# Layer C of a two-layer trunk: key-norm reciprocal from GpSimd to ScalarE, and matmuls, evictions and gate activations of the DeltaNet set-up in another order

## The edit

1. `inv_k`, the reciprocal of the key norms, is no longer a power on GpSimd but exp(-0.5 ln(ss)) on ScalarE, behind the logarithm that was there. Both now stand behind the SiLU of chunks 16 to 19, and `head_scalars` on VectorE waits for them ahead of chunk 23 instead of chunk 22; the diagonals of tile 0 are made there too, ahead of chunk 23's convolution.
2. All eight steps of gate piece 6 for tile 0 stand ahead of the decay broadcasts, and their SiLU stands ahead of the exponentials.
3. In both tiles the flips of v to token-major stand ahead of the k k^T products. In tile 0 all the sample's tokens, scalars, decay and q/k flips stand ahead of them too.
4. In tile 1 six of the eight parts of tile 0's output projection stand ahead of k k^T, and one behind each half.
5. The clearing of `state1` and the waits for stores and loads move ahead of the loop on VectorE.

```diff
--- before.py
+++ after.py
@@ -290,7 +290,7 @@
 ...
                  "list_ready", "blocks_ready", "sq_ready", "state_done",
-                 "hn_out", "tail_rows_clear", "router_w", "blank", "masked", "conv_used", "out_ready", "small_ready", "rows_diag", "rows_wide", "hss_act", "y_done", "gates_ready", "out_taken", "inv_ready"]
+                 "hn_out", "tail_rows_clear", "router_w", "blank", "masked", "conv_used", "out_ready", "small_ready", "rows_diag", "rows_wide", "hss_act", "y_done", "gates_ready", "out_taken"]
         E = {n: ev(n) for n in names}
         state_in = ev("state_in")
         S = {n: ev(f"sample_{n}") for n in ("qk", "ss", "rs", "operands", "scores", "y", "yT")}
@@ -665,20 +665,26 @@
                         L0.close(mm(bank[:, 0:16], ident[:, P - 1:P].to_broadcast([P, P]), bcum[:, 0:16]))
                     if c >= 9 and c % 4 == 1:
                         head_sums((c - 9) // 4)
-                gates = project_gates(0, 6, range(6), None)
+                project_gates(0, 6, range(KT), None)
                 n = P
                 for t in range(2):
                     c = COL[t]
                     for f in range(2):
                         row_broadcast(n, L0, src=(tmp, Sm)[f])
-                    if not t:
-                        project_gates(0, 6, range(6, KT), gates)
                     to_tokens_c(t, (2, 3))
                     if t:
-                        for k in range(4):
+                        to_tokens_c(t, (4, 5))
+                        extra_free.append((L1.full.sem, L1.full.made))
+                        for k in range(6):
                             output_part(0, k)
                     else:
                         sample_tokens(0)
+                        E["z_ready"].wait(pe)
+                        sample_tokens(1)
+                        sample_scalars()
+                        to_tokens_c(t, (4, 5))
+                        sample_decay()
+                        sample_flip_qk()
                     gates = None
                     for f in range(2):
                         bank = L0.open(pe)
@@ -687,16 +693,8 @@
                             last = mm(bank[:n, h * P:h * P + n], k_, k_)
                         L0.close(last)
                         if t:
-                            for k in (4 + 2 * f, 5 + 2 * f):
-                                output_part(0, k)
+                            output_part(0, 6 + f)
                         else:
-                            if f:
-                                sample_decay()
-                                sample_flip_qk()
-                            else:
-                                E["z_ready"].wait(pe)
-                                sample_tokens(1)
-                                sample_scalars()
                             gates = project_gates(0, 7, range(4 * f, 4 * f + 4), gates)
                         E["a_ready"].wait(pe)
                         bank = L1.open(pe)
@@ -705,9 +703,6 @@
                         L1.close(last)
                     if not t:
                         sample_scores()
-                    to_tokens_c(t, (4, 5))
-                    if t:
-                        extra_free.append((L1.full.sem, L1.full.made))
                     block_scores(t)
                     for lv in range(4):
                         if t:
@@ -1281,9 +1276,6 @@
                             projected(c, L1)
                             if p == 5:
                                 E["conv_raw"].mark(act.nop())
-                            if c == 21:
-                                E["exp_in"].wait(act)
-                                do(nc.scalar.activation(ss_log, ss_eps, ACT.Ln), E["exp_out"])
                         if p < 5:
                             E["conv_raw"].mark(act.nop())
                     if 1 <= p < 6:
@@ -1296,6 +1288,10 @@
                                 E["sq_used"].wait(act)
                             do(nc.scalar.activation(squared, zT[:, 4 * q:4 * q + 4, PAD:PAD + 2 * P], ACT.Square),
                                E["sq_ready"])
+                E["exp_in"].wait(act)
+                do(nc.scalar.activation(ss_log, ss_eps, ACT.Ln))
+                do(nc.scalar.activation(half2(inv_k), half2(ss_log)[:, :, 8:16], ACT.Exp, scale=-0.5))
+                E["exp_out"].mark(act.nop())
                 for j in range(4):
                     E["conv_done"].wait(act)
                     do(nc.scalar.activation(zT[:, 20 + j, PAD:COLS], convbuf[1][:, j, :], ACT.Silu),
@@ -1303,6 +1299,8 @@
                 E["z_ready"].mark(act.nop())
                 n = P
                 for t in range(2):
+                    if t == 0:
+                        take_gates(t, 6)
                     for f in range(2):
                         E["masked"].wait(act)
                         for h in range(4):
@@ -1321,22 +1319,19 @@
                                 do(ins, S["ss"])
                             else:
                                 order["act"].mark(ins)
+                    bank = L1.take(act)
+                    do(nc.scalar.copy(TM[:n, 20:24, :], heads4(bank[:n, :])), L1.taken)
+                    E["tm_act"].mark(act.nop())
+                    if t == 0:
+                        E["ein_ready"].wait(act, 2)
+                        do(nc.scalar.activation(c_eout, c_ein, ACT.Exp))
+                        do(nc.scalar.activation(s_eout, s_ein, ACT.Exp), E["eout_ready"])
+                        E["masked"].wait(act)
+                        do(nc.scalar.activation(s_gam, s_gam, ACT.Exp), E["p_ready"])
                     for f in range(2):
                         bank = L1.take(act)
                         do(nc.scalar.copy(AT[f][:n, :, :n], heads4(bank[:n, :])[:, :, :n]), L1.taken)
                         E["at_ready"].mark(act.nop())
-                        if t == 0 and f == 0:
-                            E["ein_ready"].wait(act, 2)
-                            do(nc.scalar.activation(c_eout, c_ein, ACT.Exp))
-                            do(nc.scalar.activation(s_eout, s_ein, ACT.Exp), E["eout_ready"])
-                    if t == 0:
-                        E["masked"].wait(act)
-                        do(nc.scalar.activation(s_gam, s_gam, ACT.Exp), E["p_ready"])
-                    bank = L1.take(act)
-                    do(nc.scalar.copy(TM[:n, 20:24, :], heads4(bank[:n, :])), L1.taken)
-                    E["tm_act"].mark(act.nop())
-                    if t == 0:
-                        take_gates(t, 6)
                     take_gates(t, 7 - t)
                     if t == 0:
                         for f in range(2):
@@ -1765,13 +1760,14 @@
                 E["conv_used"].wait(dve)
                 n = P
                 for ch in range(20, 24):
-                    if ch == 21:
+                    if ch == 22:
                         bank = side.take(dve)
                         ts(ss_eps, bank[:, 0:32], EPS, op0=ALU.add, event=side.taken)
                         signal(E["exp_in"])
-                    if ch == 22:
+                    if ch == 23:
                         E["exp_out"].wait(dve)
                         head_scalars(a3)
+                        diags_of(a3, 0)
                     E["conv_raw"].wait(dve)
                     z, o = zT[:, ch, :], convbuf[1][:, ch - 20, :]
                     cp(z[:, COL[2] - PAD:COL[2]], cconv[:, ch, 4:7])
@@ -1784,8 +1780,12 @@
                             do(v.scalar_tensor_tensor(out=o, in0=src, scalar=tap, in1=o, op0=ALU.mult, op1=ALU.add))
                     cp(tails[:, ch, 0:3], z[:, COL[2] - 2 * PAD:COL[2] - PAD])
                     cp(tails[:, ch, 3:6], z[:, COLS - PAD:COLS], E["conv_done"])
+                dve.wait_ge(out_written.sem, 16 * 8)
+                do(v.memset(state1, 0.0))
+                state_in.wait(dve, 32)
                 for t in range(2):
-                    diags_of(a3, t)
+                    if t:
+                        diags_of(a3, t)
                     for f in range(2):
                         bank = L0.take(dve)
                         tt(GAM[f][:n, :, :n], heads4(bank[:n, :])[:, :, :n], bc_mid(cst("negmask")[:n, :n], 4),
@@ -1795,8 +1795,16 @@
                     cp(TM[:n, 8:12, :], heads4(bank[:n, :]), L0.taken)
                     if not t:
                         sample_tokens(0)
-                        E["inv_ready"].wait(dve)
-                        tt(beta_k, beta[:, 0:16], inv_k, ALU.mult)
+                        sample_tokens(1)
+                        sample_scalars()
+                    bank = L0.take(dve)
+                    cp(TM[:n, 16:20, :], heads4(bank[:n, :]), L0.taken)
+                    if not t:
+                        sample_scale_qk()
+                        sample_decay()
+                        sample_qkT()
+                        E["eout_ready"].wait(dve)
+                    E["tm_act"].wait(dve)
                     for f in range(2):
```

(17 more changed lines are left out.)

## What the kernel has to compute

```python
def gdn_mixer(h, conv_buf, w_in, conv_w, a_log, dt_bias, norm_c, w_out, s0):
    qkv, bt, at, gt = split_cols(h @ w_in, C_SPLITS)
...
    q, k, v = split_cols(jax.nn.silu(conv.astype(f32)), (H_C * DK_C, H_C * DK_C, H_C * DV_C))
    q = l2norm(to_heads(q, H_C)) * DK_C ** -0.5
    k = l2norm(to_heads(k, H_C))
    beta = jax.nn.sigmoid(bt.astype(f32)).transpose(0, 2, 1)
    g = (-jnp.exp(a_log) * jax.nn.softplus(at + dt_bias)).transpose(0, 2, 1)
    y, s1 = gdn_scan(q, k, v, beta, g, s0.astype(f32))
    y = rmsnorm(y, norm_c) * jax.nn.silu(to_heads(gt, H_C).astype(f32))
    return merge_heads(y) @ w_out, s1, ext[:, -(CONV_W - 1):, :]

# inside gdn_scan, for each block of tokens
        gam = jnp.where(lower, jnp.exp(jnp.where(lower, G[..., :, None] - G[..., None, :], 0.0)), 0.0)
        a = jnp.where(strict, bc[..., :, None] * jnp.einsum('bhid,bhjd->bhij', kc, kc) * gam, 0.0)
        tri = a + eye
        u = lax.linalg.triangular_solve(tri, vc * bc[..., None], left_side=True, lower=True, unit_diagonal=True)
        w = lax.linalg.triangular_solve(tri, kc * (bc * eg)[..., None], left_side=True, lower=True, unit_diagonal=True)
```

## Baseline

| what | before |
|---|---|
| median of three runs (range) | 1503.98 us (1501.59 to 1509.3) |
| the profiled execution: its time, its span | 1509.3 us, 1507.5 us |
| TensorE busy, matmuls | 1317.3 us, 87% |
| VectorE / ScalarE / GpSimd busy | 476.7 / 246.9 / 64.4 us |
| mean granted TensorE clock | 0.970 |
| chain that ended last | TensorE 70%, DMA 19%, VectorE 6%, "issue" 3%, ScalarE 1% |

### Its profile

How to read it: one execution, slowest core, us unless ns; L and a number is a source line. 1 busy time by engine, 2 the same in 40 slices (tenths; PEclk the granted TensorE clock), 3 DMA queues, 4 the chain that set the end, 5 groups by cost and what they waited for, 6 DMA issues and landing times.

```text
span 1507.5 us, 35631 instructions
## 1 busy us (share of the span) xinstructions
PE 1317.3 (87%) x15774; PEld 850.6 (56%) x15774; DVE 476.7 (32%) x1244; ACT 246.9 (16%) x632; POOL 64.4 (4%) x100
## 2 busy tenths in 40 slices
PE   8999889999897887887899978988999888798795
PEld 6655546555554554554478666556566455455453
DVE  1033445432132121221344746344222222122132
ACT  2122213111000100010322412223001001000011
POOL 2000003000000000000200100010000000000000
PEclk8999799999999999999899989999999999999998
DMA  9743135999999999999634200137999999999996
GB/s 298 143 93 113 70 119 216 376 401 427 429 428 429 427 430 428 428 429 420 176 113 138 88 4 15 45 143 316 395 403 427 430 427 430 428 428 429 427 430 254
DMA packets 53002, 454.01 MB, mean 301 GB/s; under 512 B 5552, under 2 KB 6096, under 8 KB 28352
## 3 DMA queue, kind: packets, MB, share of 16 engines
q1 hardware_dynamic: 51024, 448.35, 73.6%
q0 software_dynamic: 1904, 4.58, 1.1%
HBM read 449.55 MB, written 3.35 MB: 300 GB/s over the span
## 4 chain that ended last, share of the span: by engine, by line
PE 70%; DMA 19%; DVE 6%; issue 3%; ACT 1%; POOL 0%; DVEq 0%; SPq 0%; ACTq 0%; POOLq 0%
PE bank L325 68%; DMA W<-in_moe_w_up 18%; PE bank L328 2%; DVE zT L2149 1%; DVE zT L2144 1%; DMA conv_sb<-in_conv_state 1%; DVE zT L2154 1%; DVE HN L1449 1%; DVE HN L1469 0%; DMA X<-in_x_prompt 0%; DVE TM L1449 0%; DVE X L1449 0%; DVE W L1449 0%; DVE gain L1449 0%; DVE W L1469 0%
## 5 line engine op out<-in xcount | busy, mean ns | idle before, releaser
L325 PE MATMUL bank<-W,zT 128*32 128x128 f32 (+2 forms) x10304 | 661.1, 404 | 85.1 <-DMA W<-in_moe_w_gate 32.0
L325 PEld LDWEIGHTS bank<-W,zT 128*32 128x32 f32 (+1 forms) x10304 | 387.5, 125 | 324.7 <-DMA W<-in_moe_w_gate 42.8
L2144 DVE TENSOR_TENSOR zT<-zT,bank 128x128 f32<-128x128 f32 x64 | 18.4, 288 | 464.5 <-PE bank L325 464.5
L325 PE MATMUL bank<-W,HT 128*32 128x128 f32 (+1 forms) x768 | 136.1, 390 | 5.7 <-issue 2.6
L325 PE MATMUL bank<-HT,W 128*128 128x288 f32 x512 | 128.9, 412 | 3.1 <-ACT zT L1179 3.1
L1422 ACT COPY zT<-bank 32x256 f32<-32x256 f32 x128 | 46.7, 364 | 448.9 <-PE bank L325 447.3
L325 PEld LDWEIGHTS bank<-HT,W 128*128 128x128 f32 x512 | 97.3, 192 | 31.0 <-ACT zT L1179 3.8
L325 PE MATMUL bank<-zT,HN 128*128 128x128 f32 (+1 forms) x832 | 103.0, 283 | 1.0 <-DVE HN L1449 0.7
L325 PEld LDWEIGHTS bank<-zT,HN 128*128 128x128 f32 (+1 forms) x832 | 97.4, 195 | 8.8 <-issue 7.4
L2154 DVE COPY zT<-bank 32x256 f32<-32x256 f32 x128 | 53.3, 416 | 137.2 <-PE bank L325 135.2
L325 PEld LDWEIGHTS bank<-W,HT 128*32 128x32 f32 (+1 forms) x768 | 61.2, 139 | 59.5 <-issue 54.5
(11 more groups left out here) (276 smaller groups left out, 918.2 us busy)
## 6 DMA issues: line engine op xcount, KB each, us to landing
W<-in_moe_w_down SPq DMA_DIRECT2D x64, 2048.0 KB, 23.2
W<-in_moe_w_gate SPq DMA_DIRECT2D x62, 2048.0 KB, 21.3
W<-in_moe_w_up SPq DMA_DIRECT2D x62, 2048.0 KB, 22.6
W<-in_ab_w_in SPq DMA_DIRECT2D x8, 2048.0 KB, 14.6
W<-in_c_w_in SPq DMA_DIRECT2D x8, 2048.0 KB, 17.3
W<-in_ab_w_out SPq DMA_DIRECT2D x2, 2048.0 KB, 7.8
TM<-in_moe_w_gate SPq DMA_DIRECT2D x2, 2048.0 KB, 20.0
zT<-in_moe_w_up SPq DMA_DIRECT2D x2, 2048.0 KB, 19.0
```

Source lines behind the costliest of these rows:

```text
L325: return nc.tensor.matmul(out, lhsT, rhs, start=start, stop=stop)
L2144: v.tensor_tensor(hid[u % 2], sg[u % 2], banks[u % 2][:, 0:P], ALU.mult).then_inc(m["hidden"], 1)
```

## Expected

The prediction took TensorE to bound the kernel where the change acts, busy all 14.00 us from 850 to 864 us. Its terms, 8.0 - 1.3 + 0.7 = 7.4 us slower, led to 1512 us, range 1503 to 1519.

## Timing with the edit

The edit cost 0.94% of the run time.

| what | before | after |
|---|---|---|
| median (range) of 4 and 4 runs | 1502.78 us (1500.98 to 1509.3) | 1516.73 us (1514.55 to 1518.49) |
| ratio to before, 95% interval | 1 | 1.0094 (1.0070 to 1.0117) |
| span of the profiled execution | 1507.5 us | 1515.5 us |
| TensorE busy | 1317.3 us | 1319.7 us |

The kernel became slower by 14 us, 0.9% of its time, with an interval of 10.5 to 17.6 us (the ratio's bounds times 1502.8). The profiled executions differ by only 8.0 us. Single executions of either kernel scatter by several microseconds, and the profiled one of the kernel before, at 1509.3 us, was the slowest of its four, so the stages of the trace are the better ruler for where the time went.

The account below looks back on a forecast made before the run.

Parts of the forecast that it names:

- Step 1: Tile 0: logarithm and exponential, each loading a table, start late; first masking some 6 us later, TensorE idle 3 to 4 us.
- Step 2: Tile 0: flipping the sample's q and k ahead of the gate products exposes its decay chain, 4 to 5 us more idle.
- Step 3: TensorE's clock: gaps at TensorE could lower the granted clock, adding one or two microseconds, outside the sum.
- Step 4: Behind the first block product: TensorE's 1.34 us wait for the gate's SiLU goes, as that bank is emptied early.
- Step 5: Tile 1: the flips no longer hide the last eviction of the transposed matrix, about 0.7 us lost.
- Step 6: Behind layer C: nothing absorbs the loss, as the first expert loads start when layer C's pieces are done; no size given.
- The other side: Tile 0: one shared table, VectorE's early work under gate products, no TensorE waits for either; about 1501 us, chance 0.07 faster.

## Afterwards

### Why the prediction was right in direction and short in size

The forecast was slower, by 8 us (1504 to 1512 us, range 1503 to 1519). The kernel became slower by 14 us (10.5 to 17.6), at 1516.7 us, inside the range. The direction and the places of the loss were as forecast, and the size was short by 6 us. Of these, 1.6 us are the lower clock in the stage that prepares tile 0 (2.2 us of its length, with 0.6 us in the forecast), 1.1 us are waits and order there (9.1 us with the clock held, with 8 forecast), and 3.3 us were found in no profile.

**Main cause.** In the stage of layer C that prepares tile 0 (from the first product of gate piece 6 to the first block product), TensorE was busy all 23.83 us before and needed 35.04 us after, with the same products. Of the 11.2 us, 6.7 us are waits that the new order made. For the other 4.5 us TensorE is busy longer with the same products, about 3.9 us of it at the lower of TensorE's two clocks, to which it fell behind those waits. Two parts of the change made most of it. With the late logarithm and exponential alone (and the head scalars and diagonals behind them), on the kernel before, the stage took 28.42 us (4.6 us more). With that chain put back in the changed kernel it took 30.35 us (4.7 us less), and with the flip of the sample's q and k moved behind products that don't depend on it as well, 26.27 us (4.1 us less). The last 2.4 us are the rest of the order. How the loss is shared depends on what is undone first: with the flip alone moved in the changed kernel the stage took 32.58 us (2.5 us less), as its wait is shorter while the norm chain is late.

**Step 1, the exponent late, and VectorE and the lane banks behind it: right.** The forecast had two table loads in a row, the first masking some 6 us later and 3 to 4 us of idle TensorE. Measured from the start of gate piece 6, the masking came 6.3 us later (848.22 - 841.95 = 6.27 us before, 853.45 - 840.91 = 12.54 us after), and TensorE waited 0.93 us for the diagonals and 3.34 us for the masking, 4.3 us together, a little more than forecast. The Trainium skill, "ScalarE: Activation LUTs", section "Table sets: the hidden batching unit", says that a logarithm followed by an exponential needs one load, as one set holds both. This trace disagrees: each of the two had a load of 1.28 us of its own ahead of it.

**Step 2, the sample's flip ahead of the gate products: the mechanism right, its wait mis-sized.** The forecast gave it 4 to 5 us of idle. The wait was 1.83 us, with 0.22 us ahead of the decay product beside it, since TensorE, at the lower clock, came to it late. With the norm chain put back it waited 2.81 us there. All waits of the stage came to 6.7 us where 8 were forecast. They are shorter because the slow products fill them: with the clock held at 1.00 all that the stage had beside its own products came to 8.5 us.

**Step 3, the granted clock: named as a risk, and mis-sized in the sum.** The forecast named it outside the sum, at one or two microseconds, and its 1512 us holds 0.6 us for it. TensorE was busy 4.5 us longer in this stage alone: the granted clock from 854.2 to 864.6 us of the changed kernel was 0.66, that is partly at 1.2 instead of 2.4 GHz, and eight flips took 1.97 us instead of 1.04. Filling the two waits with 15 products that nobody reads held the clock at 1.00 throughout. The stage's own products then took 24.4 us instead of 28.35, so the clock had cost 3.9 us of busy time, and the stage fell from 35.04 to 32.88 us. So 2.2 us of the 3.9 lay on the chain that ends the stage (1.4 us, measured against a second profile of the changed kernel with 34.32 us); the rest turned into longer waits for VectorE and ScalarE. In the timed runs the filling gave back more: the ratio to the kernel before was 1.0029 (1.0009 to 1.0048) instead of 1.0094, some 10 us, with an interval of about 5 to 14 us (an estimate from the two intervals). In the profiles all of layer C behind the start of gate piece 6 took 186.8 us instead of 194.0. How much of what came back behind the stage is due to the filling stays open: of the 5.1 us there, 1.8 us are missing in the second profile of the changed kernel as well, where TensorE's clock was 1.00 from the first block product of tile 1 on with nothing filled. The Trainium skill, "TensorE: Matmul & The Clock Gate", section "What's actually happening", says that the low level is the default and that activity releases it. The traces agree, in that the clock is 1.00 through this stage in the kernel before, where TensorE never stands still in it, and fell in it only in the kernels that have a wait of 2.66 us or more there.

**Step 4, the removed wait for the gate's SiLU: right.** 1.3 us were forecast. TensorE's 1.34 us of idle time there are gone, and from the first block product to the start of the first level the kernel takes 3.08 us instead of 4.45.

**Step 5, tile 1: right.** 0.7 us were forecast for the eviction that the flips no longer hide. The stage went from 20.28 to 21.08 us, and TensorE's wait in it is 0.72 us, for ScalarE's copy of the transposed matrix.

**Step 6, nothing behind absorbs it: right.** Layer C was 10.7 us longer (183.3 to 194.0 us to its last flips), and the 10.7 us lie just inside the interval of the timed difference (10.5 to 17.6 us). From those flips to the end the profiles have 482.2 us before and 480.6 us after, and 480.4 to 482.2 us over all kernels run, so what came behind took back under 2 us. What the median has over 10.7 us, some 3 us, was not found in the profiles, whose spans differ by 8.0 us.

**The other side did not come.** It needed logarithm and exponential in one table, and VectorE's work to fit under the gate products. Neither was so. Its 1501 us also took some 1.6 us for the earlier clearing of the state, which no row of the kernel before prices. Even with the norm chain back and the flip later the kernel took 1507.3 us beside 1505.3 us, a ratio of 1.0018 (1.0002 to 1.0033).

### What to carry to other kernels

Where one engine is busy without a gap, an order that puts a product with a long chain of small operations ahead of products that depend on nothing costs what is left of the chain when the engine gets there: moving one group of four flips behind k k^T and gate products that were ready gave back 2.5 to 4.1 us here. When a change makes TensorE wait, put the clock into the sum and not into a remark: here the waits were 6.7 us and the clock behind them another 3.9 us of busy time. Then ask how much of that lies on the chain, which here was 1.4 to 2.2 us of the stage. Price an activation that moves by the table loads that the trace shows at its old place, and by what its new place makes wait: the two small activations cost 0.45 us, their two loads 2.56 us, and VectorE stood 5.65 us, as ScalarE also had its last copies and a SiLU ahead of them.

### What the runs showed of the hardware

- In the stage of layer C that prepares tile 0 the clock fell behind waits of 2.66 us, 2.81 us and 3.34 us, and it was at 1.00 in a stage with five waits of 0.68 us and less, and in one whose waits were cut to 1.78 us and less by products that nobody reads. Long waits aren't needed for it, though. In the kernel before the clock was 0.51 and 0.50 in the two stretches below, though no single wait from 885 to 902 us was longer than 1.49 us: TensorE had been busy 4.60 us of the 5 us from 885 us, 3.31 of the next 5, and 1.18 of the 3 us in the first line. The same wait of 3.34 or 3.35 us, in the changed kernel's second profile, was followed by slow products one group later than in the first, so the place where the clock falls isn't fixed by the program alone.

```profile
895.00:898.00 3.00, 1.18 (x49) 1.05 (x50) 1.89 (x5) 1.57 (x4) 0.00 (x0) 0.51 0.00 0
898.00:902.00 4.00, 4.00 (x43) 3.46 (x44) 1.70 (x4) 0.47 (x3) 0.00 (x0) 0.50 0.01 4
```

- A faster TensorE gave back about half: with the clock held, 3.9 us less of busy time turned into 2.2 us less of stage length (1.4 us against a second profile of the changed kernel), since the rest only lengthened its waits for VectorE and ScalarE.
- Logarithm and exponential, one behind the other, each loaded a table, 1.28 us each, and the activation started 0.02 us behind the load. The Trainium skill, "ScalarE: Activation LUTs", section "What ACT_TABLE_LOAD costs", gives the load 1283 ns, which the trace bears out, and adds some 1380 ns of drain, which isn't to be seen here: from the end of the logarithm (844.33 + 0.23 = 844.56 us) to the start of the exponential at 845.87 us it is 1.31 us, load included.
